# Two-layer backbone step on eight cores: first attention loads, PSUM banks, bias products and row factors moved

### Which function is being tuned?

```python
def ada_modulate(x, cond, norm_g, w_ada, b_ada):
    shift, scale, gate = jnp.split(jax.nn.silu(cond) @ w_ada + b_ada, 3, axis=-1)
    return rms_norm(x, norm_g) * (1.0 + scale[:, None, :]) + shift[:, None, :], gate[:, None, :]

# layer 0, for context tokens and for sample tokens
h, gate = ada_modulate(y, c, norm_g, w_ada, b_ada)
a, b, ga, q, k, v, gb = jnp.split(h @ w_in, SPLITS_EVEN, axis=-1)
q = rms_norm(q.reshape(bsz, L, 8, 64), q_norm)
k = rms_norm(k.reshape(bsz, L, 8, 64), k_norm)
conv = silu(layer_norm(depthwise_conv31(a * sigmoid(b)) + conv_b))
# context: softmax over its own 256 keys; samples: window of 8 x 16 keys with a learned bias, and 512 cached keys
att = softmax(q @ k.T * ATT_SCALE + bias) @ v
y = y + gate * (concat([conv * silu(ga), att * silu(gb)]) @ w_out)
# layer 1
h, gate = ada_modulate(y, c, norm_g1, w_ada1, b_ada1)
u, g = jnp.split(h @ w_in1, 2, axis=-1)
d = [mean of u over a window of 2, 4, 8 or 16 rows, less u]     # per channel group
y = y + gate * (((d @ pool_w) * pool_scale * silu(g)) @ w_out1)
```

### What does the change do?

Keys and values of the first eight tiles, and queries and gates of the first four, are loaded during A's last group; four attention buffers and the output weights now lie over the weights of A's projections that are no longer read by then, and the output weights load there after the last value projection. The store of layer 0's rows moves from the GpSimd queue to the sync queue, and the next residual is fetched after it. In A's second half the sums of squares (`QB`) get a bank of their own and the projections keep five; the steps of the convolution's layer norm are ordered anew. The products of the exponentials with the bias factors get a label of their own, `PM`, one pair of heads later in VectorE's order. Squares and row factors of the sample tiles of layer 1 are computed by ScalarE in stage C, per group, instead of in B and in one step. Other buffers move, and waits follow them.

```diff
@@ order_a2
+            if i == len(A2) - 1 and w == 0:
+                out.append(("KVL",))
+            if i == len(A2) - 1 and w == first_qm + 4:
+                out.append(("QTL",))
...
             elif g == NGRP:
-                n = lts = 0
-                while ln and n < 4:
...
-                    out.append(ln.pop(0))
+                if lw:
+                    out += lw[0:2]
+                    del lw[0:2]
+                elif w > first_qm and lr:
+                    out.append(lr.pop())
+                elif w >= first_qm and not lr:
+                    out += lx[0:2]
+                    del lx[0:2]
+                elif not lr:
+                    k = 0
+                    while k < (3 if i == len(A2) - 1 and w < 4 else 2) and lt and 33 - len(lx) > conv_cols(lt[0][1])[1][-1][0]:
+                        out.append(lt.pop(0))
+                        k += 1
+                    out += lx[0:2 - k // 2]
+                    del lx[0:2 - k // 2]
@@ att_steps
+            if p + 1 < 4 * NT and is_sample((p + 1) // 4):
+                three[1].append(("PM", (p + 1) // 4, (p + 1) % 4))
@@ out_steps
-        steps += [[("OP", n, 0)] + ([("FQ", n - 1), ("XR", n + 1)] if n > 0 else []), [("OP", n, 1), ("FIN", n)]]
+        steps += [[("OP", n, 0)], [("OP", n, 1)] + ([("FQ", n - 1)] if 0 < n <= 8 else []) + [("FIN", n)] + ([("XR", n + 1)] if n > 0 else [])]
@@ order_c
+        sq = [("CQ", s, jj) for jj in range(len(SUPC[s][1]))] + [("CR", s)] if s >= 2 else []
+        return sq + [("CX", s, jj) for jj in range(len(SUPC[s][1]))]
...
-            out += [("FQ", 24), ("RT", 24)] + trans(1)
+            out += trans(1)
@@ build_program
+    QT = W0B[:, 0:4, 0:512].rearrange("p j (c t) -> p j c t", c=4)
+    SGB = W0B[:, 4:8, 0:512].rearrange("p j (c t) -> p j c t", c=4)
+    CK = W0B[:, 0:4, 512:1024]
+    WO0 = W0B[:, :, 1024:2048]
...
+    bank_p = ring("bank_p", PSF[0:5], bank_a, 0)
+    bank_q = ring("bank_q", PSF[5:6], bank_a, 5)
@@ sp_program
+            elif lab[0] == "KVL":
+                sp.wait_ge(*m_mm.of(7))
+                sp.wait_ge(*mm_a.of(*last_a2(A2[-2])))
+                for j in range(8):
+                    load_keys(j)
+            elif lab[0] == "QTL":
+                sp.wait_ge(*mm_a.of("QM", A2[-1], 3))
+                for n in range(4):
+                    load_queries(n)
+                    load_gates(n)
...
-        sp.wait_ge(*mm_a.of(*last_a2(A2[-1])))
...
+            elif lab[0] == "FIN":
+                n = lab[1]
+                sp.wait_ge(*y0_done.of(n))
+                sp.dma_start(out=sY0[n], in_=Y0[n % 2][:]).then_inc(*store_y0[n % 2].landed(n))
@@ pool_program
+                    if s == A2[-1]:
+                        pool.wait_ge(*mm_a.of("V", s, nt - 1))
+                        pool.dma_start(out=WO0, in_=w_out_0.rearrange("(k p) n -> p k n", p=128)).then_inc(*wo0_in.landed("WO0"))
...
-        for ring in (store_qk, store_v, store_gb, store_kv):
-            for st in ring:
-                pool.wait_ge(*st.total())
-        pool.wait_ge(*phase_a_dve.of("end"))
-        pool.drain().then_inc(*phase_a.up("end"))
-
-        pool.dma_start(out=WO0[:], in_=w_out_0.rearrange("(k p) n -> p k n", p=128)).then_inc(*wo0_in.landed("WO0"))
...
-            elif lab[0] == "FIN":
-                n = lab[1]
-                pool.wait_ge(*y0_done.of(n))
-                pool.dma_start(out=sY0[n], in_=Y0[n % 2][:]).then_inc(*store_y0[n % 2].landed(n))
@@ act_program
+            elif kind == "CQ":
...
+                act.activation(out=XNC[:, jj, :], in_=YR[s % 3][:, jj, :], func=AF.Square, accum_out=SS[:, gt:gt + 1]
+                               ).then_inc(*csq_done.up(gt))
+            elif kind == "CR":
...
+                act.activation(out=RS1[:, t0:t1 + 1], in_=SS[:, t0:t1 + 1], func=AF.Ln, bias=PRM[:, 0:1], scale=1.0 / 1024
+                               ).then_inc(*rs1_done.up("ln", s))
...
+                act.activation(out=RS1[:, t0:t1 + 1], in_=RS1[:, t0:t1 + 1], func=AF.Exp, scale=-0.5).then_inc(*rs1_done.up("rs", s))
```

More of the change, by code:

```diff
@@ L48, with __init__ @@
 class Banks:
-    def __init__(self, tiles, at, free):
-        self.tiles, self.at, self.free, self.n = tiles, at, free, 0
+    def __init__(self, tiles, at, free, old=None, first=0):
+        self.tiles, self.at, self.free, self.n, self.old, self.first = tiles, at, free, 0, old, first
     def take(self, *group):
@@ L69, in vacant @@
     def vacant(self):
+        if self.n < len(self.tiles) and self.old:
+            last = [k for k in range(self.old.n) if k % len(self.old.tiles) == self.first + self.n]
+            return self.old.free.get(last[-1], None)
         return self.free.get(self.n - len(self.tiles), None)
@@ L124, in order_a2 @@
     g = m = et = 0
-    ln = norm_work()
+    lw, lx = [("LW", w) for w in range(33)], [("LX", w) for w in range(33)]
+    lr, lt = [("LR",)], [("LT", grp, c) for grp in range(7) for c in range(4)]
     for i, s in enumerate(A2):
@@ L170, in order_a2 @@
         et += 1
-    out += ln
-    return out
+    return out + lx + lt
 def order_a():
@@ L245, in conv_cols @@
     return 1024 + 98 * w0, [(12 + w0 + i, 98 * i, 98) for i in range(min(5, 21 - w0))]
[L248 to L256, removed]
 def after_tiles(steps, extra, each):
@@ L303, in norm @@
     def norm(s):
-        return [("CX", s, jj) for jj in range(len(SUPC[s][1]))] if s <= NSUP else []
+        sq = [("CQ", s, jj) for jj in range(len(SUPC[s][1]))] + [("CR", s)] if s >= 2 else []
+        return sq + [("CX", s, jj) for jj in range(len(SUPC[s][1]))]
     def trans(s):
@@ L320, in order_c @@
             out += [("CU", s, jj, 0), ("CU", s, jj, 1)] + nx[jj:jj + 1]
+        nx = nx[4:]
+        out += nx[0:1]
         for cc in range(8):
@@ L324, in order_c @@
             out.append(("CG", s, cc))
+            if 2 <= cc <= 5:
+                out += nx[cc - 1:cc]
             if s == last and cc == 3:
@@ L441, in build_program @@
     WAQ = [sb(ea, f"WAQ{i}", [8, 128], BF16) for i in range(2)]
+    HT1 = sb(ea, "HT1", [8, 512], BF16)
+    sb(ea, "GAPA", [32])
     TMP = [sb(ea, f"TMP{i}", [512]) for i in range(4)]
-    HT = [sb(ea, f"HT{i}", [8, 512], BF16) for i in range(2)]
+    HT = [sb(ea, "HT0", [8, 512], BF16), HT1]
     SQ = [sb(ea, f"SQ{i}", [512], BF16) for i in range(2)]
@@ L478, in build_program @@
     NU = 10
+    SG1 = [sb(ec, f"SG1{i}", [8, 512], BF16) for i in range(2)]
+    WO1 = sb(ec, "WO1", [8, 1024], BF16)
     YR1 = sb(ec, "YR1", [4, 1024])
     BND = sb(ec, "BND", [32, 128], BF16)
-    WO1 = sb(ec, "WO1", [8, 1024], BF16)
+    U1 = [sb(ec, f"U1{i}", [1024], BF16) for i in range(4)]
+    YR2 = sb(ec, "YR2", [4, 1024])
     sb(ec, "GAPC", [432])
     H1A = sb(ec, "H1A", [8, 512], BF16)
[L484 to L487, removed]
+    U1 += [sb(ec, f"U1{i}", [1024], BF16) for i in range(4, NU)]
     YR = [WAR[:, 0:8192].bitcast(F32).rearrange("p (a b) -> p a b", a=4), YR1, YR2]
@@ L498, in build_program, with ring @@
     PSB = [es.enter_context(nc.psum_tensor(f"psb{i}", [128, 1024], BF16)) for i in range(2)]
-    def ring(name, tiles):
-        return Banks(tiles, tables.setdefault(name, {}), tables.setdefault(name + ".free", {}))
+    def ring(name, tiles, old=None, first=0):
+        return Banks(tiles, tables.setdefault(name, {}), tables.setdefault(name + ".free", {}), old, first)
     bank_a = ring("bank_a", PSF[0:6])
+    bank_p = ring("bank_p", PSF[0:5], bank_a, 0)
+    bank_q = ring("bank_q", PSF[5:6], bank_a, 5)
     bank_v = ring("bank_v", [PSB[i][:].bitcast(F32) for i in range(2)])
@@ L515, in build_program @@
     tc_done, set_done, sc_done, mod0_mm, mod0_done = (sem(n) for n in ("tc_done", "set_done", "sc_done", "mod0_mm", "mod0_done"))
-    phase_a_dve, phase_a = sem("phase_a_dve"), sem("phase_a")
+    phase_a_dve = sem("phase_a_dve")
     x_in = sems("x_in", 4)
@@ L580, in build_program @@
     store_y0 = sems("store_y0", 2)
+    csq_done = sem("csq_done")
     w1_in, wut_in = (sem(n) for n in ("w1_in", "wut_in"))
@@ L628, in sp_program, with stored, load_queries, load_gates @@
     def sp_program(sp):
+        def stored(j, q):
+            i = POS[[j in tiles for _, tiles in STA].index(True)]
+            n = 2 * i + q
+            sp.wait_ge(*store_qk[n % 3].of(n))
+            sp.wait_ge(*(store_v if q else store_gb)[i % 2].of(A2[i]))
+        def load_queries(n):
+            stored(n, 0)
+            sp.dma_start(out=QT[:, n % 4, :, :], in_=sQ[:, n, :, :]).then_inc(*qg_in[n % 4].landed(n, "q"))
+        def load_gates(n):
+            sp.dma_start(out=SGB[:, n % 4, :, :], in_=sGB[:, n, :, :]).then_inc(*gb_in[n % 4].landed(n))
+        def load_keys(j):
+            stored(j, 1)
+            sp.dma_start(out=KW[:, j % 8, :, :], in_=sK[:, j, :, :]).then_inc(*kv_in[j % 8].landed(j, "k"))
+            sp.dma_start(out=VW[:, j % 8, :, :].rearrange("p h d -> p (h d)"), in_=sV[:, j, :]).then_inc(*kv_in[j % 8].landed(j, "v"))
```

(109 more changed lines are left out.)

22 lines of the change are left out of this document (6 added, 16 removed).

### What did one profiled run look like?

How to read it: one execution, slowest core, us unless ns; L and a number is a source line. 1 busy time by engine, 2 the same in 40 slices (tenths; PEclk the granted TensorE clock), 3 DMA queues, 4 the chain that set the end, 5 groups by cost and what they waited for, 6 DMA issues and landing times.

```text
span 1158.5 us, 22400 instructions; the slowest of 8 cores (1144.6 to 1158.5 us)
## 1 busy us (share of the span) xinstructions
PE 967.0 (83%) x8048; PEld 514.3 (44%) x8048; DVE 519.9 (45%) x910; ACT 558.9 (48%) x873; POOL 99.0 (9%) x155
## 2 busy tenths in 40 slices
PE   0279999898999767784447999899997999999997
PEld 0234445454555324332224555555543545455453
DVE  2024335323454865352133666566640355353546
ACT  2146666542525444757225668788854413314120
POOL 4000000000111110000201111100010000000001
PEclk9999999998999978987576999999998999999999
DMA  9968785699985563415999979845276030221203
GB/s 203 170 123 225 200 187 119 175 239 269 226 245 140 122 147 87 140 60 149 201 177 187 225 164 210 194 145 192 91 198 148 1 146 37 110 93 54 92 19 127
DMA packets 97832, 174.78 MB, mean 151 GB/s; under 512 B 19448, under 2 KB 65672, under 8 KB 96320
## 3 DMA queue, kind: packets, MB, share of 16 engines
q0 software_dynamic: 55232, 75.10, 31.4%
q1 hardware_dynamic: 42496, 98.26, 29.3%
HBM read 152.04 MB, written 52.46 MB: 177 GB/s over the span
## 4 chain that ended last, share of the span: by engine, by line
PE 67%; DMA 12%; ACT 8%; DVE 6%; issue 5%; another core or an unknown queue 1%; POOL 0%; POOLq 0%; ACTq 0%; DVEq 0%; SPq 0%
PE psd L1006 11%; PE psd L1015 11%; PE psb L1116 7%; PE psd L1151 7%; PE psd L1181 7%; PE psd L1140 6%; PE psd L1070 4%; DMA W0B<-w_ada 4%; PE psd L1089 3%; ACT PT L1352 3%; DMA WO<-w_out 2%; PE psb L952 2%; DMA WAR<-sW 2%; DMA sY<-XY 2%; PE psd L1168 2%
## 5 line engine op out<-in xcount | busy, mean ns | idle before, releaser
L1352 ACT ACTIVATE PT<-psd 128x768 bf16<-128x768 f32 (+1 forms) x236 | 168.8, 776 | 99.7 <-PE psd L1070 97.5
L1006 PE MATMUL psd<-HT,W0B 128*128 128x512 bf16 (+2 forms) x672 | 158.2, 385 | 16.4 <-DVE QKT L1519 13.4
L1006 PEld LDWEIGHTS psd<-HT,W0B 128*128 128x128 bf16 x672 | 63.6, 103 | 89.0 <-issue 36.9
L1015 PE MATMUL psd<-WAR,HT 128*128 128x512 bf16 x400 | 90.4, 388 | 13.0 <-DMA WAR<-w_in 12.4
L1181 PE MATMUL psd<-WO,ZGA 128*128 128x512 bf16 x384 | 84.8, 379 | 0.0
L1519 DVE SCALAR_TENSOR_TENSOR QKT<-psd,PRM,TMP 128x512 bf16<-128x512 f32 (+2 forms) x56 | 39.9, 713 | 100.1 <-ACT TMP L1303 100.1
L1610 DVE TENSOR_TENSOR PT<-PT,WAR 128x1280 bf16<-128x1280 bf16 (+1 forms) x68 | 54.9, 808 | 52.4 <-ACT PT L1352 52.0
L1070 PE MATMUL psd<-QT,KW 64*128 64x128 bf16 x792 | 55.2, 232 | 27.2 <-ACT PT L1352 9.7
L1292 ACT ACTIVATE SQ<-psd 128x512 bf16<-128x512 f32 (+2 forms) x56 | 31.4, 561 | 83.9 <-PE psd L1006 82.6
L1015 PE MATMUL psd<-W0B,HT 128*128 128x512 bf16 x280 | 67.6, 392 | 2.5 <-DVE KV L1531 2.5
L1015 PEld LDWEIGHTS psd<-WAR,HT 128*128 128x128 bf16 x400 | 39.3, 99 | 63.8 <-issue 19.9
(11 more groups left out here) (168 smaller groups left out, 1611.2 us busy)
## 6 DMA issues: line engine op xcount, KB each, us to landing
WAR<-sW SPq DMA_DIRECT2D x34, 480.0 KB, 9.4
sY<-XY POOLq DMA_DIRECT2D x25, 512.0 KB, 4.5
REG<-xs SPq DMA_DIRECT2D x19, 512.0 KB, 8.0
XY<-xs SPq DMA_DIRECT2D x17, 512.0 KB, 4.8
YR<-sY SPq DMA_DIRECT2D x16, 512.0 KB, 6.0
KV<-ebias SPq DMA_DIRECT2D x8, 832.0 KB, 5.3
REG<-w_ada POOLq DMA_DIRECT2D x12, 512.0 KB, 11.8
ys<-YR POOLq DMA_DIRECT2D x12, 512.0 KB, 2.9
```

The source lines that it names most:

```text
L1006: mm = pe.matmul(ps[:, :N], lhsT=w[:, k, col:col + 128], rhs=hT[:, k, :N], start=(k == 0), stop=(k == 7))
L1015: mm = pe.matmul(ps[:, :], lhsT=hT[:, k, jj * 128:(jj + 1) * 128], rhs=w[:, k, col:col + 512], start=(k == 0), stop=(k == 7))
L1352: act.activation(out=pt[:, :, 3 * gi:3 * gi + k, :].rearrange("p h a b -> p h (a b)"), in_=bank_s.tile(*lab)[:, :, :k * 128], func=AF.Exp) ...
```

### How long did it take before?

| what | before |
|---|---|
| time, median of 3 runs (lowest, highest) | 1157.6 us (1152.68, 1204.34) |
| the profiled execution: its time, span of its slowest core | 1160.36 us, 1158.5 us |
| span of the other cores | 1144.6 to 1156.7 us |
| busy: PE, DVE, ACT, POOL | 967.0, 519.9, 558.9, 99.0 us |
| PE waits in 360 to 620 us: L996 for ACT's squares; L1116 for the output weights | 7.5 us in 7 times; 3.7 us once |
| granted clock of PE from 540 to 560 us | 0.54 |
| chain of waits: store of layer 0's rows (sY<-XY) that begins at 582.81 us | 19.56 us |
| median from issue to landing: sY<-XY; residual XY<-xs | 4.5 us; 4.8 us |

### What happened to the run time?

Change in run time: +0.41%.

The changed kernel is not faster: the ratio of its time to that of the kernel before is 1.0041, with a 95% interval of 1.0025 to 1.0057, so it takes some 0.4% longer. The medians of 19 executions each are 1161.35 and 1156.33 us. In some executions of these kernels the cores of one die or both run slower; the ratios leave those executions out, the medians of 19 do not.

A forecast was written before the change was run, and what follows sets the result against it. The prediction took TensorE to be waiting for data where the change acts. Gains of 26 + 6 + 8 + 4 = 44 us, less 2 lost to the sync queue, gave 1115 us, range 1096 to 1138.

The forecast's parts named there:

- Early loads: Before the attention: keys, values, four query and gate tiles and output weights move from DMA share 1.03 to 0.28.
- The bias products that move later on VectorE: In VectorE's order: the bias products only move later, counted as nothing.
- Two microseconds for the sync queue's new order: Sync queue waits for each finished row tile before fetching the next residual: 2 us lost.
- the forecast's worst case: First ten output tiles each expose a store and a load, 9.3 us: 93 us lost, about 1207 us; slower 0.05.
- The waits at the start of the attention: Between last projection and steady attention: four TensorE waits, 31.1 us together, of which 26 us counted as removed.
- 6 us of clock: Same stretch: TensorE granted 0.61 of its clock with 26.93 us of work; steadier flow returns about 6 us.
- The 9.7 us wait for a query tile: One of the four waits before steady attention, seemingly rooted with the others in a DMA share of 1.03.
- The bank for the sums of squares and the reordered norm: Last projections: waits of 10.9 and 7.5 us; five projections open instead of three, with reordered normalisation, gain 8 us.
- Layer 1: Waits of 4.57 and 1.36 us follow one computation of the factors for all samples; 4 us counted as gained.
- the squares added on ScalarE: In layer 1: the added squares fall on ScalarE, said to be idle most of that layer.

### Why was the prediction wrong?

The main cause of the outcome: the change gains most of what was expected of it, and three waits that it brings along eat that up. With these three taken out, and all else of the change left in, the kernel took 1123.01 us, a ratio of 0.9717 (0.9695 to 0.9740) to the kernel before, against 1.0041 for the change as it is. The difference is 0.0324 of 1156 us, or 37 us; what is left is a gain of about 33 us where 42 were forecast. The forecast was 1115 us. Stage times below are medians of the eight cores in one profiled execution each.

- **Early loads were said to go into an emptier time. This step failed first.** The 4 MB of output weights and the query tiles do go out while the transfers have room, but the last of eight tables of bias factors must come through then too. It took 18.43 us to land; before, tables took 5.3 us by the median. ScalarE reaches its exponential of that table in order and stood 17.53 us, the queries' and keys' scaling behind it stood as well, and TensorE waited 18.58 us for a bank. With the table ahead of the query tiles and the weights behind it, the table took 5.8 us, ScalarE stood 0.58 us there and the end of the projections (from the first transpose of the convolution's norm to the last sum of squares) took 87.2 us instead of 105.0; the ratio was 0.9912. The Trainium skill, page "DMA: Bandwidth & Descriptors", section "Issuing engines are not separate DMA queues", says that transfers of all issuing engines run on the same 16 DMA engines and interleave; the trace agrees: the table is in the sync queue and the weights in GpSimd's, with a DMA share of 1.02.
- **The bias products that move later on VectorE were priced at nothing. This cost most.** They landed behind residual arithmetic that waits for TensorE's own output product, so TensorE waited for VectorE twelve times, 12.7 us in all, and in sample tiles 3 to 12 its granted clock on the slowest core was 0.90 to 0.92. These tiles took 145.7 us instead of 127.4. With nothing but these products put back they took 129.0 us, the waits were 0.7 us, and the ratio was 0.9864.
- **Two microseconds for the sync queue's new order were too few.** The next residual is fetched only behind a finished tile's store. With the fetch put back, and the context tiles' squares with it, the stretch between the attention's last product with the values and layer 1 fell from 17.9 to 12.3 us and sample tiles 3 to 12 became 3.0 us shorter. As a price of 5 to 9 us in these stretches it is real (the whole kernel became 9 to 14 us shorter, and the rest of that is not accounted for), but the forecast's worst case, in which ten tiles would pay 9.3 us each, is far off.
- **The waits at the start of the attention: three of four went, the clock did not come back.** Four waits of 31.1 us were read there; 26 us of them and 6 us of clock were counted. From the last sum of squares to the last context tile the kernel gained 22.9 us, nearly all of it idle time (43.5 to 21.5 us): TensorE's busy time fell only from 39.7 to 38.9 us, and its granted clock rose only from 0.62 to 0.65, so the 6 us of clock are under 1. The 9.7 us wait for a query tile was put down to the full DMA engines. It stayed at 10.3 us, and the sync queue's order offers a reason: it waits 10.1 us until the first residual has landed before it issues the second, and the query tile comes behind that. That this order alone is the cause was read from the trace and not tried.
- **The bank for the sums of squares and the reordered norm: the time came, but not as counted.** 8 of 18.4 us of waits for the query scaling and for squares were counted as gone. With the bias table out of the way the end of the projections gained 15.4 us (102.6 to 87.2). But most of the waits only changed their place: TensorE then waited 15.1 us for the one bank that the sums of squares now have, until ScalarE had read it. For the same 460 products TensorE's busy time fell from 79.7 to 70.0 us, with the granted clock up from 0.885 to 0.980, and its idle time from 24.1 to 17.1 us. So the larger part of the gain came with a clock that the forecast did not count here. How much is the bank's and how much the order's was not separated.
- **Layer 1: the number agrees, the mechanism does not.** 4 us were counted for two waits of 4.57 and 1.36 us; they fell to 1.3 and 1.46. But the squares added on ScalarE were not free as counted: TensorE's waits there for ScalarE's copies and gates grew from 3.7 to 8.0 us on the slowest core of each profiled execution, and all its waits in layer 1 from 11 to 12 us. The 3.3 us by which the stage is shorter (304.4 to 301.1) go with a higher granted clock (0.978 to 0.993) and lie within what the cores differ by (301.6 to 307.3 us before). That about the forecast's 4 us came out is luck, as far as the traces show.

What stays open: the median core is no faster after the change (1148.3 against 1147.0 us over the comparable executions), and the slowest stands further from the fastest (22.4 against 13.2 us). By these means the spread makes most of the 0.4% that the changed kernel takes longer; what widens it is not shown.

### What carries over to other kernels?

A transfer that is moved into a quiet stretch must be priced against every transfer that is still needed there, above all one that an engine working in order is about to reach. An operation that moves later in one engine's order costs what the operations now ahead of it wait for, not its own 0.8 us: follow each of them to its releaser, and if that is the engine that will wait for the moved one, the loop stalls. A change with several parts should be timed by its parts, for here a gain of about 33 us and losses of about 37 came out as next to nothing. And a waiting time that goes where it was predicted to go is not yet a gain: in layer 1 and at the bank of the sums of squares the waits came back under another name.

### What did the runs show of the hardware?

- A table of 832 KB landed in 18.43 us beside a 4 MB load from another queue and behind eight loads of 128 KB in its own; issued ahead of them it took 5.8 us, and the median before was 5.3 us.
- Ten waits for the bias products in ten sample tiles, none longer than 2.3 us and 11.0 us together, went with a granted clock of TensorE of 0.90 to 0.92, which is time at the lower of its two levels mixed in; without them it was 0.97 to 1.00. The busy time of the same 1740 products was 128.1 and 118.8 us and the idle time 19.1 and 11.2 us, so the lower clock cost 9.3 us and the waiting itself 7.9 us.
